# Six panels of 512 inputs rebuilt as seven half-size products, with the gates applied quarter by quarter

### What is the reference?

```python
def branch_merge(ya, yb, yc, gates, w_branch, w_out):
    ga, gb, gc = jnp.split(jax.nn.sigmoid(gates), N_BRANCH, axis=-1)
    m = ga * (ya @ w_branch[0]) + gb * (yb @ w_branch[1]) + gc * (yc @ w_branch[2])
    return m @ w_out
...
x = x + gt1 * branch_merge(ya, yb, yc, gates, w_branch[i], w_out[i])
if not last:
    ...
    xc = xc + gt1c * branch_merge(yac, ybc, ycc, gatesc, w_branch[i], w_out[i])
```

### What was edited?

In the first layer the six branch panels go through `products` too, with blocks of 256 inputs instead of 512 (`kt=2`, 28 matmuls of 256 tokens each). VectorE has a new function, `prepare_branch`, for the sums of the weights and of the branch's outputs, and `branch_sums` in place of `merge_tile`: it assembles a panel into SBUF and multiplies each quarter with the gate as it is done, and for the third to sixth panel adds it to the merged sum. ScalarE copies two products of each panel (`branch_copies`). The first four panels have the order p6, p2, p1, p7, p5, p4, p3, the last two p1, p2, p6, p7, p5, p4, p3. The sums for a panel are formed within the assembly of the panel ahead of it, part 0 after p7 and part 1 after p3.

```diff
--- before.py
+++ after.py
@@ -51,6 +51,8 @@
 SUM_SLOT = 6
 NBANK = 8
 PRODUCTS = ("p6", "p2", "p1", "p7", "p5", "p3", "p4")
+BRANCH_PRODUCTS = ("p6", "p2", "p1", "p7", "p5", "p4", "p3")
+LATE_PRODUCTS = ("p1", "p2", "p6", "p7", "p5", "p4", "p3")
 OUT_PRODUCTS = ("p1", "p2", "p6", "p7", "p5", "p3", "p4")
 LOG_EXP, EXP_TANH = "natural_log_exp_and_others", "exp_and_others"
 ASIDE_FIRST, ASIDE_THEN, ASIDE_LAST = (5, 8), 3, 1
@@ -410,6 +412,7 @@
         normed_at, sums_done, turned_panels = [], [], []
         SUM = ring[:, SUM_SLOT * SLOT:NSLOT * SLOT].rearrange("p (m k n) -> p m k n", m=6, k=4)
         S2_W, S3_W, S4_W, T1_H, T2_H, T4_H = (SUM[:, m] for m in range(6))
+        T1_B, T2_B, T4_B = rstd.rearrange("p (k n) -> p k n", k=2), S2_W[:, 2:4, :], S4_W[:, 2:4, :]
 
 
 
@@ -456,6 +459,7 @@
         UT, VG, TG = view(8192, 4, 512), view(21504, 4, 512), view(23552, 4, 512)
         KT3, QT3, V3 = UT, VG, TG
         YCU = Y2[2]
+        BRANCH_SUMS = view(6144, 4, 512)
         OUT_SUMS = (view(6144, 4, 512), view(18432, 4, 512))
         MBS = (view(0, 8, 512), view(0, 8, S))
         GS = [view(o, 4, 512) for o in (12288, 18432)]
@@ -584,22 +588,26 @@
             def read_by(who):
                 return sum(r[-1] == who for r in banks.uses)
 
-            def products(rows=False, src=H, order=PRODUCTS, before={}):
+            def products(rows=False, src=H, order=PRODUCTS, before={}, kt=4):
 
 
                 panel = {}
 
                 def product(name):
                     if name == order[0]:
-                        taken = next_chunks(2)
+                        taken = next_chunks(kt // 2)
                         for slot, loaded, count in taken:
                             pe.wait_ge(loaded, count)
-                        low, high = (slot.rearrange("p (k n) -> p k n", k=4) for slot, _, _ in taken)
-                        turned_panels.append((low, high, [(loaded, count) for _, loaded, count in taken], {}))
-                        panel.update(p1=(low[:, :, 0:S], src[:, 0:4, 0:S]), p2=(high[:, :, 0:S], src[:, 4:8, 0:S]),
-                                     p3=(S4_W, src[:, 4:8, S:2 * S]), p4=(high[:, :, S:2 * S], T4_H),
-                                     p5=(low[:, :, S:2 * S], T1_H), p6=(S2_W, T2_H), p7=(S3_W, src[:, 0:4, S:2 * S]))
-                    if name in ("p6", "p3"):
+                        slots = [slot.rearrange("p (k n) -> p k n", k=4) for slot, _, _ in taken]
+                        low, high = slots if kt == 4 else (slots[0][:, 0:2, :], slots[0][:, 2:4, :])
+                        turned_panels.append((low, high, [(loaded, count) for _, loaded, count in taken], {},
+                                              None if kt == 4 else src))
+                        t1, t2, t4 = (T1_H, T2_H, T4_H) if kt == 4 else (T1_B, T2_B, T4_B)
+                        b11, b21 = src[:, 0:kt, 0:S], src[:, kt:2 * kt, 0:S]
+                        b12, b22 = src[:, 0:kt, S:2 * S], src[:, kt:2 * kt, S:2 * S]
+                        panel.update(p1=(low[:, :, 0:S], b11), p2=(high[:, :, 0:S], b21), p3=(S4_W, b22), p4=(high[:, :, S:2 * S], t4),
+                                     p5=(low[:, :, S:2 * S], t1), p6=(S2_W, t2), p7=(S3_W, b12))
+                    if name in ("p6", "p3" if kt == 4 else "p4"):
                         pe.wait_ge(sums_ready.sem, sums_ready.nth("pe"))
                     if name in before:
                         pe.wait_ge(before[name].sem, before[name].nth("pe"))
@@ -608,14 +616,14 @@
                     if banks.due:
                         pe.wait_ge(*banks.due)
                     for j in range(2):
-                        for k in range(4):
+                        for k in range(kt):
                             still, moving = (t, w) if rows else (w, t)
-                            ins = mm(o[:, j * S:(j + 1) * S], still[:, k, j * P:(j + 1) * P], moving[:, k, :], start=k == 0, stop=k == 3)
+                            ins = mm(o[:, j * S:(j + 1) * S], still[:, k, j * P:(j + 1) * P], moving[:, k, :], start=k == 0, stop=k == kt - 1)
                     ins.then_inc(banks.filled, 1)
                     turned_panels[-1][3][name] = read_by("a")
-                    if name in ("p5", "p4"):
+                    if name in ("p5", "p4") if kt == 4 else name == order[-1]:
                         chunks_done(1)
-                    if name == "p4":
+                    if name == order[-1]:
                         state["summed"] = len(banks.uses)
 
                 return [lambda name=name: product(name) for name in order]
@@ -1076,7 +1084,8 @@
                 merge_tiles = []
                 for b in MERGE_ORDER[0:2]:
                     for _ in range(2):
-                        merge_tiles += (tiles_T(H, qtok, readers=("a",)) if last else products()) + tiles_T(Y2[b], qtok, 4)
+                        merge_tiles += (tiles_T(H, qtok, readers=("a",)) if last else products()) 
+                        merge_tiles += tiles_T(Y2[b], qtok, 4) if last else products(src=Y2[b], order=BRANCH_PRODUCTS, kt=2)
                 gate_steps = 4 if last else len(PRODUCTS)
                 for step in merge_tiles[0:gate_steps]:
                     step()
@@ -1166,14 +1175,22 @@
                 for step in gate_tiles[ahead:]:
                     step()
                 pe.wait_ge(y_ready.sem, y_ready.nth("pe"))
-                gemm_T(1, Y2[MERGE_ORDER[2]], qtok, 4)
+
+                def last_branch():
+                    if last:
+                        gemm_T(1, Y2[MERGE_ORDER[2]], qtok, 4)
+                    else:
+                        for step in products(src=Y2[MERGE_ORDER[2]], order=LATE_PRODUCTS, kt=2):
+                            step()
+
+                last_branch()
                 attention_done.append(len(banks.uses))
                 if last:
                     gemm_T(1, H, qtok, readers=("a",))
                 else:
                     gemm_products()
                 gates_done.append(len(banks.uses))
-                gemm_T(1, Y2[MERGE_ORDER[2]], qtok, 4)
+                last_branch()
                 shift_rows()
                 written = []
                 if last:
@@ -1761,8 +1778,10 @@
 
             def prepare(part, ahead):
 
-                low, high, loaded, _ = turned_panels[panels_read[0] + ahead]
-                if part == 0:
+                low, high, loaded, _, branch = turned_panels[panels_read[0] + ahead]
+                if branch is not None:
+                    prepare_branch(part, low, high, loaded, branch)
+                elif part == 0:
                     for sem_, count in loaded:
                         v.wait_ge(sem_, count)
                     ve.tensor_tensor(S3_W, low[:, :, 0:S], low[:, :, S:2 * S], ALU.subtract).then_inc(v_step.sem, v_step.up())
@@ -1773,6 +1792,31 @@
                 else:
                     v.wait_ge(sums_ready.sem, sums_ready.made)
                     ve.tensor_tensor(S4_W, high[:, :, 0:S], S2_W, ALU.subtract).then_inc(sums_ready.sem, sums_ready.up())
+
+            halved = []
+
+            def prepare_branch(part, low, high, loaded, m):
+
+                b11, b12, b21, b22 = (m[:, k:k + 2, t:t + S] for k in (0, 2) for t in (0, S))
+                s2, s3, s4 = (w[:, 0:2, :] for w in (S2_W, S3_W, S4_W))
+                if part == 1:
+                    v.wait_ge(sums_ready.sem, sums_ready.made)
+                    ve.tensor_tensor(T4_B, T2_B, b21, ALU.subtract)
+                    ve.tensor_tensor(s4, high[:, :, 0:S], s2, ALU.subtract).then_inc(sums_ready.sem, sums_ready.up())
+                    return
+                if m not in halved:
+                    halved.append(m)
+                    ve.tensor_tensor(b12, b22, b12, ALU.subtract).then_inc(v_step.sem, v_step.up())
+                    v.wait_ge(v_step.sem, v_step.made)
+                for sem_, count in loaded:
+                    v.wait_ge(sem_, count)
+                ve.tensor_tensor(T2_B, b12, b11, ALU.add).then_inc(v_step.sem, v_step.up())
+                ve.tensor_tensor(s3, low[:, :, 0:S], low[:, :, S:2 * S], ALU.subtract).then_inc(v_step.sem, v_step.up())
+                v.wait_ge(v_step.sem, v_step.made)
+                ve.tensor_tensor(T1_B, b22, T2_B, ALU.subtract)
+                ve.tensor_tensor(low[:, :, S:2 * S], low[:, :, S:2 * S], high[:, :, S:2 * S], ALU.add).then_inc(v_step.sem, v_step.up())
+                v.wait_ge(v_step.sem, v_step.made)
+                ve.tensor_tensor(s2, low[:, :, S:2 * S], low[:, :, 0:S], ALU.subtract).then_inc(sums_ready.sem, sums_ready.up())
 
             def half_tokens(i):
 
@@ -1860,7 +1904,7 @@
 
                 return dst[:, 2 * t:2 * t + 2, f * S:(f + 1) * S] if rows else dst[:, 2 * f:2 * f + 2, t * S:(t + 1) * S]
 
-            def assemble(name, dst, rows=False, more=True):
+            def assemble(name, dst, rows=False, more=True, merge=None, final="p4", ahead=True):
 
                 if name in ("p6", "p2"):
                     return
```

(68 more changed lines are left out.)

### Where does the old version spend its time?

One profiled execution on the slowest core, in us unless ns is written; L12 is line 12 of the kernel. 1 busy time (PEld: TensorE's weight loads), 2 busy tenths in 40 slices (PEclk: granted clock), 3 DMA queues, 4 the chain that ended last, 5 costly groups with the idle time before them and its releaser, 6 DMA issues.

```text
span 2781.6 us, 33305 instructions
## 1 busy us (share of the span) xinstructions
PE 2540.8 (91%) x14311; PEld 1736.9 (62%) x14311; DVE 972.2 (35%) x1960; ACT 467.5 (17%) x1023; POOL 60.6 (2%) x91
## 2 busy tenths in 40 slices
PE   8999999999999999999999998888999998666666
PEld 5678888668887877767774333334788885232322
DVE  2535501344523876654451111111574322110101
ACT  1320001131102133232121111113121211000001
POOL 1010000000000100000000000000100000000000
PEclk9999999999999999999999999999999999777877
DMA  8676444474444411211559999999414278999997
GB/s 299 231 180 182 158 156 143 145 269 128 148 167 154 114 61 49 74 61 61 212 212 394 417 421 421 421 421 347 130 59 174 99 294 336 421 421 421 420 421 312
DMA packets 202982, 664.44 MB, mean 239 GB/s; under 512 B 14226, under 2 KB 60596, under 8 KB 153940
## 3 DMA queue, kind: packets, MB, share of 16 engines
q1 hardware_dynamic: 193952, 641.97, 60.6%
q0 software_dynamic: 8688, 20.28, 2.9%
q10 hardware_dynamic: 196, 0.06, 0.0%
HBM read 661.12 MB, written 9.57 MB: 241 GB/s over the span
## 4 chain that ended last, share of the span: by engine, by line
PE 74%; DMA 21%; DVE 3%; ACT 2%; issue 1%; ACTq 0%; DVEq 0%
PE ps L555 28%; DMA ring<-in_w_e 21%; PE ps L613 16%; PE ps L1305 9%; PE ps L822 5%; PE ps L576 3%; PE ps L1255 1%; PE ps L1282 1%; PE ps L794 1%; PE ps L714 1%; PE ps L1094 1%; PE ps L1046 1%; PE ps L1059 1%; PE ps L1116 1%; PE ps L1034 1%; PE ps L730 1%
## 5 line engine op out<-in xcount | busy, mean ns | idle before, releaser
L1305 PE MATMUL ps<-ring,arena 128*32 128x256 f32 (+1 forms) x4344 | 589.8, 528 | 181.2 <-DMA ring<-in_w_e 173.3
L555 PE MATMUL ps<-normed,ring 128*128 128x256 f32 x2624 | 582.0, 383 | 3.7 <-ACT normed L2413 1.7
L555 PEld LDWEIGHTS ps<-normed,ring 128*128 128x128 f32 x2624 | 500.3, 192 | 79.0 <-issue 4.5
L1305 PEld LDWEIGHTS ps<-ring,arena 128*32 128x32 f32 (+1 forms) x4344 | 194.7, 133 | 557.2 <-DMA ring<-in_w_e 264.3
L613 PE MATMUL ps<-ring 128*128 128x256 f32 x912 | 208.7, 383 | 2.5 <-DVE ring L1772 2.5
L555 PE MATMUL ps<-arena,ring 128*128 128x256 f32 (+1 forms) x704 | 198.5, 438 | 1.3 <-DVE small L1433 1.3
L613 PEld LDWEIGHTS ps<-ring 128*128 128x128 f32 x912 | 173.8, 192 | 29.6 <-issue 6.3
L613 PE MATMUL ps<-normed,ring 128*128 128x256 f32 x768 | 171.6, 380 | 0.1
L555 PEld LDWEIGHTS ps<-arena,ring 128*128 128x128 f32 x704 | 131.9, 190 | 57.6 <-issue 42.7
L613 PEld LDWEIGHTS ps<-normed,ring 128*128 128x128 f32 x768 | 144.4, 190 | 21.3 <-issue 1.7
L822 PE MATMUL ps<-arena,ring 128*128 128x256 f32 x704 | 152.3, 379 | 0.0
(11 more groups left out here) (302 smaller groups left out, 2307.1 us busy)
## 6 DMA issues: line engine op xcount, KB each, us to landing
ring<-in_w_e SPq DMA_DIRECT2D x363, 1024.0 KB, 20.3
ring<-in_w_in SPq DMA_DIRECT2D x56, 1024.0 KB, 5.5
ring<-in_w_ada SPq DMA_DIRECT2D x48, 1024.0 KB, 7.5
ring<-in_ffn_w_up SPq DMA_DIRECT2D x88, 512.0 KB, 6.3
ring<-in_ffn_w_down SPq DMA_DIRECT2D x22, 1024.0 KB, 5.2
ring<-in_dil_w_qkv SPq DMA_DIRECT2D x18, 1024.0 KB, 5.2
arena<-in_w_e SPq DMA_DIRECT2D x16, 1024.0 KB, 12.7
ring<-in_sb_w_qkv SPq DMA_DIRECT2D x12, 1024.0 KB, 15.4
```

The source lines that it names most:

```text
L555: ins = mm(o[:, 0:n], slots[k // 4][:, k % 4, f * P:(f + 1) * P], src[:, k, 0:n], start=k == 0, stop=k == kts - 1)
L1305: ins = mm(o[w * g:w * g + w, 0:cols], lhs(2 * c + j), part, start=c == 0 and j == 0, stop=c == KT // 2 - 1 and j == 1)
```

### What were the times without the change?

| | before |
|---|---|
| time, median of 3 runs | 2786.95 us (2783.3 to 2788.45) |
| profiled execution, its own time | 2783.41 us |
| its span in the trace | 2781.6 us |
| TensorE (PE) busy over the span | 2540.8 us (91%) |
| VectorE (DVE) busy over the span | 972.2 us (35%) |
| ScalarE (ACT) busy over the span | 467.5 us (17%) |

### What was predicted before the run?

TensorE was taken as the limit, busy throughout the windows shown. 9.9 us saved less 8 to 10 given back in waits for VectorE made about 1.5 us faster: 2785.5 us, range 2777 to 2794.

### Did it help?

New time over old: 1.0022, so close to no change.

The change made the kernel slower: 2789.74 us against 2784.05 us (medians of 20 runs each), ratio 1.0022 with a 95% interval of 1.0014 to 1.0030, so 4 to 8 us.

What follows compares the result with a forecast made beforehand.

Steps and rivals of the forecast that it cites:

- The gain: TensorE's branch panels: seven half-size products take 12.1 us against 13.73 plain, 1.64 us less per panel, 9.9 for six.
- The last wait: Behind the last branch panel: VectorE done at about 22 us, TensorE at about 16, so the output's p2 waits 6 us.
- the gate multiplications: VectorE's added work in each branch panel: four multiplications with the gate, priced at 0.75 us.
- The wait of the gate panel: The gate panel after the fifth branch panel, behind the attention: TensorE waits some 1 to 2 us for VectorE.
- The sum: Whole change: 9.9 us saved, 8 to 10 given back in waits, likeliest about 1.5 us faster.
- The attention: Attention windows: VectorE goes to 80 to 90% busy, and TensorE waits 2 us for the next gate panel's sums.
- the strongest way to the other side: VectorE falls behind throughout the attention, 3 us at each of four panels, about 2796 us; chance of slower 0.18.

### Why was the prediction wrong?

**The main cause.** TensorE has 1.64 us less work in each of the six panels, but the last one loses more than that at one place. Behind it stands the output projection, whose second product needs the whole merged sum, and only the first product (3.45 us) lies in between. VectorE has to assemble, multiply and add that panel in quarters, and does the output panel's weight sums between them. So TensorE stood still for 5.0 us at the second product, and then ran most of that product at half its clock, 6.1 us instead of 3.45. With only the sixth panel left plain the kernel took 2782.78 us (ratio to the kernel before 0.9994), with all six 2789.74 us (1.0022); in the traces the sixth panel alone lost 6.2 us net.

**The gain was right.** The prediction held that seven half-size products take 12.1 us where the plain panel takes 13.73. The trace shows 1.73 us from product to product, 12.1 for seven. 9.9 us were there to be had.

**The last wait was right.** It held that VectorE would be done about 22 us after the last panel's start, and that the output's second product would wait 6 us. The panel started at 1365.63 and the merged sum was there at 1386.6, 21 us later; the second product came 5.3 us later than without a wait. That VectorE's order makes this wait was shown by moving the output panel's sums (4.9 us) behind the merge: the wait went to 0.5 us with 1.1 us at the next product, and the kernel to 2782.26 us (ratio 0.9992). One price in it was read from a row of another instruction: the gate multiplications were put at 0.75 us, from one that also takes a value per partition (0.748 us), and took 0.69.

**The wait of the gate panel was right.** 1 to 2 us were forecast for the gate panel behind the fifth branch panel, and 2.0 us were measured.

**The step that failed: a wait was priced at its own length.** The sum had 8 to 10 us for waits and no term for what follows one. Before the change the granted clock was 1.00 in every window from 1120 to 1420 us, and TensorE was busy for all of them. Within the wait of 5.0 us, and behind the one of 2.0 us, it fell to 0.50, the 1.2 GHz level, and stayed there for part of the next product: 2.7 us were lost in the output's second product (6.14 us to the next one, not 3.45) and 1.8 us in the gate panel's first (5.22, not 3.45). With matmuls of no use in the two waits, the waits stayed and the products ran at full clock; the stretch from the fifth gate panel to the router took 134.0 us and not 138.4, and the kernel 2786.4 us (ratio 1.0006). These 4.4 us are the largest miss. The Trainium skill (TensorE: Matmul & The Clock Gate, Part 1) says that the array's clock is halved by default and that activity releases it; the trace agrees, with 0.50 behind the wait and 1.00 behind the filled one.

**The attention was under-priced.** 2 us of waits were forecast for the four panels there, against 6.6 us saved. The waits were 3.4 us, and none was the one forecast, for the sums of a gate panel: they were 1.33 and 0.19 us for VectorE's softmax steps, and 1.85 for ScalarE, whose exponentials wait for VectorE in their turn. VectorE's new work stood in front of the attention's own: ahead of the wait of 1.85 us it worked on a branch panel from 1247.4 to 1256.4 us without a gap, and began the softmax step behind it only then. VectorE was busy for 118.7 of 160 us (74%), from 85.2; 80 to 90% had been forecast. Four other kernels that keep these four panels show a net gain of 2.85 us in the attention, the whole change's own trace 1.27, because the clock fell after the wait of 1.85 us in that trace alone. With only these four panels changed the kernel was faster, 2781.3 us (ratio 0.9983, 0.9974 to 0.9992). So the strongest way to the other side that the prediction named, VectorE falling behind throughout the attention, is not what happened.

**The account.** For the two panels behind the attention the forecast was 6 us and 1 to 2 us of waits, less 3.3 saved, so 4 to 5 us lost. Measured: 5.3 and 2.1 us of waits (by the starts of the products), 2.7 and 1.8 us of slow clock, less 3.3, so 8.6; the trace has 8.5.

**The forecast's own sum.** Its waits, 2, 6 and 1 to 2 us, come to 9 to 10 and not 8 to 10, which leaves 0 to 0.9 us of the 9.9 saved, and not 1.5. The measured time lies near the forecast time partly because the forecast started 2.9 us too high; the change itself was missed by 7.2 us, 1.5 faster against 5.7 slower.

**Why four additions cost more than one.** The merged sum was added in one instruction of 2048 elements before the change:

```profile
L2138 DVE TENSOR_TENSOR arena<-arena 128x2048 f32<-128x2048 f32 x4 | 9.2, 2292 | 0.1
```

It is now added in four of 512 (4 x 0.69 = 2.8 us). The Trainium skill (VectorE: DVE Perf Modes, "The TRN2 errata — SBUF-src ops pay a fixed extra latency per instruction") gives such an addition as (N + 151) cycles at 0.96 GHz, 691 and 2291 ns; the trace agrees, with 692 and 2292 ns.

### What carries over to other kernels?

Price a new wait of the limiting engine at its length plus the slow work behind it: a wait of 5 us on TensorE cost 8 us here. A wait of 2 us cost 3.9 us in two traces and about 2 us in a third, so the slow work is a risk and not a certainty. When an algorithm trades TensorE's work for VectorE's, take it panel by panel: where TensorE had other work while VectorE caught up it paid (2.85 us over four panels), and in the last panel, in front of a product that needs the whole sum, it lost 6.2 us net, more than twice that. There, look first at what stands in VectorE's queue ahead of the value that is waited for: with 4.9 us of sums moved behind it the kernel took 2782.26 us and not 2789.74.

### What did the runs show of the hardware?

- The same wait does not always have the same end. A wait of 2.0 us was followed by a fall of TensorE's clock to 0.50 and a slow product in two traces (5.38 us), and by a product at full clock in the third (3.69 us). Behind a wait of 1.85 us the clock fell in one of five traces. The wait of 5.0 us stood in one trace alone, with a fall.
- Matmuls whose result is thrown away, in the waits of 2.0 and 5.0 us, kept the clock at 1.00 and were worth 4.4 us of a loss of 6. They delayed nothing that can be seen: the product behind the longer wait still started 8.71 us after the one in front of it.
- The same stretch of TensorE's work repeats to the hundredth: the part through the attention took 185.55 or 185.56 us in four traces of four different kernels, and 187.14 us in a fifth, where the clock fell. Whole runs of one kernel scatter over 7 to 12 us.
